# q/k norm of a hybrid block: squares as a high and a low fp32r part instead of one fp32 operand

**Profile.** The page is one execution under the profiler, slowest core; times in us unless marked ns, Lnnn a source line. Parts: engine busy times, 40 slices in busy tenths (PEclk is TensorE's granted clock), DMA queues, the critical chain, the costliest instruction groups (busy, mean ns, idle before and its releaser), DMA issues.

```text
span 979.4 us, 13576 instructions
## 1 busy us (share of the span) xinstructions
PE 926.3 (95%) x4511; PEld 760.6 (78%) x4512; DVE 631.0 (64%) x862; ACT 527.1 (54%) x768; POOL 116.1 (12%) x164
## 2 busy tenths in 40 slices
PE   4999999999999987999999999999999999999993
PEld 3877767776878876888888788888888888888882
DVE  6655557889749998333249665756576667767541
ACT  7366655333148887322243466656565656666531
POOL 1000000111200110200000121111211111211111
PEclk8999999999999998999997999999999999999998
DMA  8211111447849700443255697979899797979923
GB/s 253 65 44 44 44 43 57 127 129 187 224 128 243 159 2 1 172 151 110 106 203 202 201 364 223 343 247 322 278 287 352 236 360 219 359 237 339 284 44 43
DMA packets 92437, 181.87 MB, mean 186 GB/s; under 512 B 13765, under 2 KB 34290, under 8 KB 92402
## 3 DMA queue, kind: packets, MB, share of 16 engines
q1 hardware_dynamic: 82498, 146.80, 45.3%
q0 software_dynamic: 9904, 34.61, 14.2%
HBM read 150.98 MB, written 30.41 MB: 185 GB/s over the span
## 4 chain that ended last, share of the span: by engine, by line
PE 75%; DVE 12%; ACT 7%; issue 3%; DMA 2%; POOL 0%; SPq 0%; DVEq 0%; ACTq 0%; POOLq 0%
PE ps L1663 40%; PE ps L1396 10%; PE ps L1493 9%; PE ps L1477 5%; DVE rt L1064 4%; PE ps L1634 2%; ACT pr L834 2%; PE ps L1571 1%; DVE pr L1129 1%; PE ps L1527 1%; PE ps L1444 1%; PE ps L1670 1%; PE ps L1510 1%; DVE st_lo L1068 1%; PE ps L1541 1%
## 5 line engine op out<-in xcount | busy, mean ns | idle before, releaser
L1180 DVE TENSOR_TENSOR wlo<-raw,whi 128x1024 fp32r<-128x1024 f32 x192 | 225.3, 1221 | 49.8 <-ACT whi L880 47.3
L880 ACT ACTIVATE whi<-raw 128x1024 fp32r<-128x1024 f32 x192 | 196.0, 1056 | 34.4 <-PE ps L1663 24.1
L1663 PE MATMUL ps<-whi,xTh 128*128 128x512 f32 x384 | 153.6, 400 | 1.7 <-DVE xTl L1340 1.7
L1663 PE MATMUL ps<-whi,xTl 128*128 128x512 f32 x384 | 150.9, 393 | 0.0
L1663 PE MATMUL ps<-wlo,xTh 128*128 128x512 f32 x384 | 149.5, 389 | 0.0
L1396 PE MATMUL ps<-hnTh,wih 128*128 128x512 f32 x256 | 108.9, 425 | 0.0
L1396 PE MATMUL ps<-hnTl,wih 128*128 128x512 f32 x256 | 101.4, 396 | 0.0
L1396 PE MATMUL ps<-hnTh,wil 128*128 128x512 f32 x256 | 101.4, 396 | 0.0
L1663 PEld LDWEIGHTS ps<-whi,xTl 128*128 128x128 f32 x384 | 72.1, 188 | 17.0
L1663 PEld LDWEIGHTS ps<-whi,xTh 128*128 128x128 f32 x384 | 72.2, 188 | 16.1 <-issue 1.9
L1663 PEld LDWEIGHTS ps<-wlo,xTh 128*128 128x128 f32 x384 | 72.2, 188 | 15.2
(11 more groups left out here) (297 smaller groups left out, 1621.8 us busy)
## 6 DMA issues: line engine op xcount, KB each, us to landing
raw<-in_w_expert_gate SPq DMA_DIRECT2D x64, 512.0 KB, 5.5
raw<-in_w_expert_up SPq DMA_DIRECT2D x64, 512.0 KB, 6.0
raw<-in_w_expert_down SPq DMA_DIRECT2D x64, 512.0 KB, 10.4
wraw<-in_w_in SPq DMA_DIRECT2D x20, 512.0 KB, 4.7
qk_rows<-st_hi POOLq DMA_DIRECT2D x16, 256.0 KB, 2.4
qk_rows<-st_lo POOLq DMA_DIRECT2D x16, 256.0 KB, 3.4
qs<-qk_rows SPq DMA_DIRECT2D x8, 512.0 KB, 10.0
kh<-qk_rows SPq DMA_DIRECT2D x8, 512.0 KB, 11.9
```

What stands on the lines that cost most here:

```text
L880: A(whi[NC * j + c][:].rearrange("p k n -> p (k n)"), raw[:, j, c, :], ACT.Copy).then_inc(hi_ready[j], 1)
L1180: V.tensor_tensor(wlo[NC * j + c][:].rearrange("p k n -> p (k n)"), raw[:, j, c, :], whi[NC * j + c][:].rearrange("p k n -> p (k n)").bitc ...
L1663: last = mm_(ps[:, bank, :], lhs[a][:, n, :], rhs, start=(n == 0 and a == 0 and w is whi), stop=(n == (KD, KD, KE)[j] - 1 and a == 1))
```

**Old kernel.**

- time, median of 3 runs: 985.29 us (982.76 to 987.43)
- profiled execution, its own time: 981.41 us
- span of the profiled execution: 979.4 us
- mean granted TensorE clock over the span: 0.984
- PE, PEld busy: 926.3, 760.6 us
- DVE, ACT, POOL busy: 631.0, 527.1, 116.1 us
- 190 to 210 us: PE, DVE, ACT, POOL busy: 20.00, 18.70, 6.68, 3.21 us

**Reference program.**

```python
proj = hn @ w_in[l]                                   # 1024 x 1024 by 1024 x 2560, float32
x_lru, g_lru, q, k, v = jnp.split(proj, splits, axis=-1)
...
q = rms_norm(q.reshape(B, S, N_HEADS, 2, HEAD_DIM), q_norm_g[l])
k = rms_norm(k.reshape(B, S, N_HEADS, 2, HEAD_DIM), k_norm_g[l])

def rms_norm(x, g):
    y = xf * lax.rsqrt(jnp.mean(xf * xf, axis=-1, keepdims=True) + EPS)
    return y * g
```

**Patch.** ScalarE makes a rounded copy `sqh` of the squares; GpSimd makes the rest, `sql`, in the place of `sq`; TensorE multiplies both with a rounded `ones_r`. GpSimd's stores of j - 3 now stand behind the low part of j in its order.

```diff
+    sqh = at("sqh", A1 + 2 * XW, [P, 2, HALF], F32R)
+    sql = at("sql", A3, [P, 2, HALF], F32R)
...
-            for j in range(4 * NM):
-                store_qk(j)
+            def square_low(j):
+                pool.wait_ge(qk_sq_high, j + 1)
+                nc.gpsimd.tensor_tensor(sql[:, j % 2, :], sq[:, j % 2, :], sqh[:, j % 2, :].bitcast(F32),
+                                        ALU.subtract).then_inc(qk_sq_low, 1)
+
+            for j in range(4 * NM + 3):
+                if j < 4 * NM:
+                    square_low(j)
+                if j >= 3:
+                    store_qk(j - 3)
...
                             A(sq[:, j % 2, :], ps[:, g % 4, :], ACT.Square).then_inc(qk_sq, 1)
+                            act.wait_ge(qk_sq, j + 1)
+                            if j == 0:
+                                act.wait_ge(om_ready, NM - 1)
+                            A(sqh[:, j % 2, :], sq[:, j % 2, :], ACT.Copy).then_inc(qk_sq_high, 1)
...
+            dve.wait_ge(consts_built, 1)
+            V.tensor_copy(ones_r[:], ones_blk[:]).then_inc(ones_rounded, 1)
...
             def qk_norm(j):
-                pe.wait_ge(qk_sq, j + 1)
+                pe.wait_ge(qk_sq_low, j + 1)
                 if j >= 2:
                     pe.wait_ge(qk_rms, j - 1)
-                mm_(ps[:, 4 + j % 2, :], ones_blk[:], sq[:, j % 2, :], start=True, stop=True).then_inc(qk_mm, 1)
+                mm_(ps[:, 4 + j % 2, :], ones_r[:], sqh[:, j % 2, :], start=True, stop=False)
+                mm_(ps[:, 4 + j % 2, :], ones_r[:], sql[:, j % 2, :], start=False, stop=True).then_inc(qk_mm, 1)
```

More of the change, by code:

```diff
@@ L211, in build_block @@
     ones = const("ones", [P, P])
+    ones_r = const("ones_r", [P, P], F32R)
     bd = at("bd", A1 + 4112 + 4096, [P, 2, NM, P])
@@ L291, in build_block @@
         qk_sq = sem("qk_sq")
+        qk_sq_high = sem("qk_sq_high")
+        qk_sq_low = sem("qk_sq_low")
+        ones_rounded = sem("ones_rounded")
         qk_mm = sem("qk_mm")
@@ L1453, in y_norm @@
                         start=True, stop=True).then_inc(y_norm_mm, 1)
+            pe.wait_ge(ones_rounded, 1)
             for u in range(2, 4 * NM):
```

**Predicted.** The prediction took the ScalarE-VectorE chain of waits to set the pace: ten turns' copies add 6.5 us, two more copies 1.3 us. Most of these 7.8 us reaches the end: 985.3 + 7.5 = 992.8 us, range 986.5 to 997 us.

**Outcome.** Change in run time: +1.3%.

| | before | changed |
|---|---|---|
| time, median of 4 runs | 984.15 us (982.76 to 987.43) | 997.98 us (993.24 to 998.55) |
| ratio to before | | 1.0129, 95% interval 1.0106 to 1.0152 |
| span of the profiled execution | 979.4 us | 996.6 us |

The change makes the kernel slower by 13.8 us between the medians. The prediction had 992.8 us with a range of 986.5 to 997.0 us: the direction is as forecast, the size is nearly double, and the median lies 1 us above the range. The profiled execution took 998.55 us, the slowest of the four. The fastest took 993.24 us, with a mean granted clock of TensorE of 0.983 where the others have 0.971 to 0.973, and no trace of it was kept; so the part of the loss that hangs on the clock may be smaller in some executions.

What follows compares the result with a forecast made beforehand.

Steps and rivals of the forecast that it cites:

- TensorE looks full but does not set the pace: In the q/k groups, 134 to 242 us: waits over ScalarE and VectorE set the pace, one turn taking 5.91 us.
- The rival of the prediction: In the q/k groups: copy hides in VectorE's slack, TensorE sets the pace, 6.5 us saved, 978.8 us; faster by over 0.5%: 0.08.
- The copy lengthens ten turns by 0.65 us: On ScalarE between square and square root: 6.5 us more in all; VectorE hides the copy in about three other turns.
- GpSimd's subtraction is off the chain: In the q/k groups: subtraction takes 1.4 us, perhaps twice that; its sum is needed only a turn later, some 6 us.
- TensorE's saving becomes idle time: In the q/k groups: the cheaper column sums, 0.41 us a group or 6.5 us in all, only leave TensorE idle.
- Two more copies on the chain: One ahead of the LRU part's activations, one ahead of the last weight unit: 1.3 us more.
- After the stretch TensorE is busy without a break: Behind the q/k groups: most of the 7.8 us delay reaches the end, 7.5 us in the forecast time.

**Why the prediction was right in direction and too small.**

The main cause of the slower kernel is the new copy of the squares on ScalarE. The pace of the q/k stretch is set by a turn of ScalarE and VectorE: square, square root of the group before, reciprocal (3.36 us), product with the gain, rounding, next square. The copy stands between the square and the square root, and a turn grows from 5.91 to 6.57 us. In the changed kernel twelve turns took 80.43 us against 73.85, 6.58 us of a loss of 13.8 us. With the copy alone added to the kernel before they took 80.39 us, and the kernel 1.0106 of before (the change 1.0129). With the copy moved behind the square root they took 74.47 us, and half of the loss was gone (1.0062 instead of 1.0129).

Point by point, each step of the prediction first:

- TensorE looks full but does not set the pace: right. With one fp32r product for each sum, about 10 us less of TensorE's work and no copy, the kernel took 987.4 us against 983.35, and not the 974 us that it would have if TensorE set the pace. The rival of the prediction, that the copy hides and TensorE sets the pace (978.8 us), fell with it.
- The copy lengthens ten turns by 0.65 us, 6.5 us in all, and VectorE hides it in about three others: right. The twelve turns between the fourth and the sixteenth square (j = 3 and j = 15) grew by 6.58 us: nine by about 0.66 us, the last by 0.59, and two, in which VectorE had extra work, by 0.01.
- GpSimd's subtraction is off the chain: right for the turns, not for the edges. It took 1.28 us alone, where the prediction had 1.4 us and perhaps twice that, and 1.95 to 2.10 us beside a VectorE operation on two inputs. Without it the twelve turns were the same 80.43 us and the time 996.4 us (1.0109 of before). But it made one VectorE product on the chain take 2.11 us instead of 1.22, and it is the last thing that TensorE waits for ahead of the v groups, 0.4 us. The first is what the Trainium skill says in "SBUF — State Buffer", section "Who interferes with whom": a VectorE instruction with two SBUF inputs contends with a GpSimd instruction that reads SBUF, and the later one is held up. The trace agrees: the product started at 159.41 us, inside the subtraction (158.49 to 160.44 us), and without the subtraction it took 1.22 us.
- TensorE's saving becomes idle time: right, but this is the step that failed, by what it left out. Idle time was counted as worth nothing. In this kernel it costs where TensorE is on the chain, since its granted clock fell behind its long waits: to 0.79 of full speed on average from 142 to 150 us, after a wait of 3.17 us, and to 0.83 from 240 to 260 us, after one of 4.24 us. It was 1.00 in both stretches before. The four matmuls of the LRU's gates took 3.44 us instead of 1.98, the first six v groups behind the stretch 35.55 instead of 33.25. These 3.8 us were in no term of the sum, and are the larger part of what it missed (13.8 us measured, 7.5 forecast). Small products of no use put into the two waits brought both back to the old durations (1.98 and 33.25 us) and the ratio down from 1.0129 to 1.0071.
- Two more copies on the chain, one ahead of the LRU part's activations and one ahead of the rounding of the last block of weights, 1.3 us: 0.65 and 0.66 us with the copy alone, as forecast. In the full change these two pieces (first to fourth square, sixteenth square to the v groups) grew by 3.00 and 1.02 us, through the clock, the slowed product and the last subtraction.
- After the stretch TensorE is busy without a break, so most of the delay, 7.5 of 7.8 us, reaches the end: right as to the passing on. In the traces the 12.9 us at the end of the first six v groups were not made up behind them. It was the 7.8 that was too small.

The account of the trace, counted from the first square to the end of the first six v groups, has 12.9 us: 7.9 of copies, 3.8 of clock, 0.9 of VectorE's slowed product, 0.4 of the last subtraction. The medians differ by 13.8 us, and the interval of the ratio is 10.4 to 15.0 us, so the account covers the loss within its uncertainty. It is the account of one execution, whose whole span is 17.2 us longer than that of the one before; the 1.3 us ahead of the first square and the 3 us behind the v groups stay open. The kernel with small products in its waits won 5.7 us between the ratios, more than the 3.9 us that its trace shows up to there; whether the rest is noise or also the clock wasn't shown.

**What to carry to other kernels.**

An engine that the profile shows at 100% need not be the one that sets the pace: count one turn of the chain of waits, and see which instructions the new one is placed between. The same copy cost 0.66 us a turn in front of the square root and nothing behind it. And when work is taken from TensorE while another engine keeps the pace, look at what stands behind the new waits: its next products may run at half the clock, so that less work ends later. It does so where those products are on the chain; a drop amid the turns, after a wait of 3.09 us, cost nothing, and the turn there took 6.56 us like its neighbours.

**What the runs showed of the hardware.**

- Less TensorE work made a kernel slower: one fp32r product for each sum gave 1.0033 of before (1.0020 to 1.0045), the same product made four times 0.9996 (0.9981 to 1.0012). The first had TensorE's granted clock at 0.90 from 240 to 260 us, the second at 1.00.
- The two levels of the clock, 2.4 and 1.2 GHz, are seen in 512-column fp32r products that follow one another. In the changed kernel they started every 0.23 us at a granted clock of 1.00, and every 0.43 us from 171.4 to 174.4 us, where it was 0.50. Behind a short wait such a product was recorded with 0.50 us, behind the wait of 4.24 us with 0.79.
- The clock need not fall in the wait itself: in the changed kernel TensorE waited 3.09 us, worked at the full clock from 169.91 to 171.4 us, and ran at half of it after that.
- A wait alone doesn't tell whether the clock falls: in the matmuls of the LRU's gates a wait of 3.17 us was followed by the lower clock in two kernels, one of 3.02 us in another was not (four products in 1.99 us). Ahead of the sum over the heads of a group, one of 3.15 us was followed by a product of 0.79 us, and one of 3.52 us in another kernel by one of 0.50 us, with the clock down to 0.50 only 1.5 us later.
- A subtraction of 128 x 512 elements took 1.28 us on GpSimd and 0.68 us on VectorE. The Trainium skill, "GPSIMD Engine Reference", section "Engine selection", has GpSimd about twice as slow for two-input operations; the trace agrees with 1.9.
